# Layer 1's input weights: batch 1 reloads bf16 copies that batch 0 stored, instead of casting them again

### Which function is being tuned?

```python
def odd_mixer(h, w_in, ...):              # layer 1; layer 0 has its own mixer
    z = h @ w_in                          # [2048,1024] @ [1024,2560] per batch row
    su, gc, ca, cb, gd = jnp.split(z, [Wc, 2 * Wc, 2 * Wc + Wd, 2 * Wc + 2 * Wd], axis=-1)
    y = s5_ssm(su, ...)
    ya, yb = jnp.split(y @ glu_w + glu_b, 2, axis=-1)
    ssm_out = ya * jax.nn.sigmoid(yb) * jax.nn.silu(gc)
    conv_out = conformer_conv(ca, cb, dw, ln_g, ln_b, pw) * jax.nn.silu(gd)
    return jnp.concatenate([ssm_out, conv_out], axis=-1) @ w_out

for i in range(2):                        # reference: x is f32 [16, 2048, 1024]
    h = rms_norm(x, pre_norm_g[i])
    y = (even_mixer if i == 0 else odd_mixer)(h, ...)
    x = x + rms_norm(y, post_norm_g[i])
```

### Which lines change?

Batch row 0's tiles are loaded and cast by GpSimd as before; after the second chunk of each, SyncE stores the bf16 tile from its ring buffer to an internal tensor w1b in memory. Batch row 1's tiles (n of 20 and more) are loaded from w1b by SyncE, without a cast; a load waits for the store of what it reads and of what it overwrites. Row 0's loads n = 8 to 19 wait too for the store of the tile that they overwrite. To free a semaphore for the stores, s_hf is merged into s_ini, and the loads of row 0 count on the semaphores of layer 0's weights.

```diff
@@ -316,6 +316,8 @@
             full.append(("wo", 0))
         if it == ("qk", 3, 3, 3):
             full.append(("wo", 1))
+        if it[0] in ("su", "cb", "ca", "gc", "gd") and it[1] == 0 and it[3] == 1:
+            full.append(("w1s", W1_AT[(it[0], it[2])]))
         if it[0] in ("su", "cb", "ca", "gc", "gd") and it[3] == 3 and n1 < 40:
             full.append(("w1", n1))
             n1 += 1
...
@@ -378,6 +380,7 @@
     o_prm = dr("o_prm", [8, 128, 260])
     o_lngb = dr("o_lngb", [128, 64])
     o_taps = dr("o_taps", [32, 128, 640])
+    w1_d = dr("w1b", [20, 128, 1024], "Internal", BF16)
     mix_d = dr("mix", [NB, 8, 128, SEQ], "Internal", BF16)
     su_d = dr("su", [NB, 512, SEQ], "Internal", BF16)
     g_d = dr("g", [NB, 512, SEQ], "Internal", BF16)
...
@@ -507,7 +510,7 @@
         ea = buf[1][:, :].bitcast(F32)
 
         sd_mm, s_cst, s_cstp, s_ini = sem("sd_mm"), sem("s_cst"), sem("s_cstp"), sem("s_ini")
-        s_id, s_hf = sem("s_id"), sem("s_hf")
+        s_id, w1_st = sem("s_id"), sem("w1_st")
         r_free = [sem(f"r_free{i}") for i in range(8)]
         w_ld = [sem(f"w_ld{i}") for i in range(16)]
         x_ld = [sem(f"x_ld{i}") for i in range(3)]
...
@@ -569,9 +572,15 @@
             s = (12 * u + t) % 16
             return s, Wr[:, s * 1024:(s + 1) * 1024].rearrange("p (k n) -> p k n", k=8)
 
-        def wslot_count(u, t):
-            s = (12 * u + t) % 16
+        def wslot_count(u, t, s=None):
+            s = (12 * u + t) % 16 if s is None else s
             return 16 * sum(1 for v in range(u + 1) for r in range(12) if r != 5 and (12 * v + r) % 16 == s and 12 * v + r <= 12 * u + t)
+
+        def w1_ready(e, n):
+            if n < 20:
+                e.wait_ge(w_ld[n % 8], wslot_count(3, 11, n % 8) + 16 * (n // 8 + 1))
+            else:
+                e.wait_ge(w1_ld[n % 8], 16 * sum(m % 8 == n % 8 for m in range(20, n + 1)))
 
         def stores_done(e, b, upto):
             for i in range(4):
...
@@ -829,6 +838,12 @@
                         e.wait_ge(cb_s, 3 * (i + 1))
                         for h in range(2):
                             e.dma_start(out=cs_d[16 * h + 4 * i:16 * h + 4 * i + 4, :, :].rearrange("g p n -> p g n"), in_=cso[i % 2][64 * h:64 * h + 64, :, :]).then_inc(cb_st[i % 2], 16)
+                    elif k == "w1s":
+                        n = it[1]
+                        w1_ready(e, n)
+                        if n:
+                            e.wait_ge(w1_st, 16 * n)
+                        e.dma_start(out=w1_d[n, :, :], in_=w1[n % 8].rearrange("p k n -> p (k n)")).then_inc(w1_st, 16)
                     elif k in ("su", "ca", "gc", "gd"):
                         b, m, c = it[1:]
                         n = GST_ORD[it]
...
@@ -843,6 +858,12 @@
                         e.wait_ge(p_win, 32)
                         e.wait_ge(p_halo, 34)
                         e.dma_start(out=gv2, in_=pre_g[1:2, :].partition_broadcast(128)).then_inc(g_gt, 16)
+                    elif k == "w1" and it[1] >= 20:
+                        n = it[1]
+                        f = n - 8
+                        made(e, (W1_TILES[f % 20][0], f // 20, W1_TILES[f % 20][1], 3))
+                        e.wait_ge(w1_st, 16 * (max(n - 20, min(f, 19)) + 1))
+                        e.dma_start(out=w1[n % 8].rearrange("p k n -> p (k n)"), in_=w1_d[n - 20, :, :]).then_inc(w1_ld[n % 8], 16)
                     elif k == "pL":
                         ch = it[1]
                         if ch == 0:
...
@@ -981,7 +1002,7 @@
                     elif k == "bias":
                         u = it[1]
                         e.wait_ge(q_stm, u + 1)
-                        e.wait_ge(s_ini, 2)
+                        e.wait_ge(s_ini, 6)
                         room(e, it)
                         e.matmul(rb(it)[:, 0:16], lhsT=onesf[:], rhs=statm[:], start=True, stop=True).then_inc(sd_mm, 1)
                     elif k == "gate":
...
@@ -1083,7 +1104,7 @@
                         b, m, c = it[1:]
                         n = 20 * b + W1_AT[(k, m)]
                         if c == 0:
-                            e.wait_ge(w1_ld[n % 8], 16 * (n // 8 + 1))
+                            w1_ready(e, n)
                         if (k, m, c) == ("su", 0, 0):
                             for tt in range(16):
                                 taken(e, ("tr1", b, tt))
...
@@ -1738,12 +1759,12 @@
                 for dst, src in ((e8, cd["e8"]), (trineg, cd["trineg"])):
                     e.dma_start(out=dst[:], in_=src[:, :]).then_inc(s_cstp, 16)
                 e.dma_start(out=poolw[:].rearrange("p g n -> p (g n)"), in_=e_pool_w[:, :]).then_inc(s_cstp, 16)
-                e.memset(half[:, 0:1], -0.5).then_inc(s_hf, 1)
-                e.memset(half[:, 1:2], 0.5).then_inc(s_hf, 1)
-                e.memset(half[:, 2:3], math.pi / 2).then_inc(s_hf, 1)
+                e.memset(half[:, 0:1], -0.5).then_inc(s_ini, 1)
+                e.memset(half[:, 1:2], 0.5).then_inc(s_ini, 1)
+                e.memset(half[:, 2:3], math.pi / 2).then_inc(s_ini, 1)
                 for g in range(2):
                     e.memset(ub[g][:, 0:16], 0.0).then_inc(p_halo, 1)
-                e.wait_ge(s_hf, 3)
+                e.wait_ge(s_ini, 6)
                 lvs = 0
                 for it in SCHED:
                     k = it[0]
...
@@ -1830,16 +1851,15 @@
                         e.tensor_tensor(out=e_sn, in0=e_e, in1=e_sn, op=ALU.mult).then_inc(e_pl, 1)
                         e.wait_ge(e_pl, 2)
                         e.tensor_scalar(out=e_pi, in0=e_sn, scalar1=e_sgn[:, 1:2], scalar2=None, op0=ALU.mult).then_inc(e_pl, 1)
-                    elif k == "w1":
+                    elif k == "w1" and it[1] < 20:
                         n = it[1]
                         if n == 0:
                             e.wait_ge(a_pv, 3 * NS)
                             e.wait_ge(a_out, 24)
                         if n >= 8:
-                            f = n - 8
-                            made(e, (W1_TILES[f % 20][0], f // 20, W1_TILES[f % 20][1], 3))
-                        t = n % 20
-                        e.dma_start(out=w1[n % 8].rearrange("p k n -> p (k n)"), in_=o_w[:, t * 1024:(t + 1) * 1024]).then_inc(w1_ld[n % 8], 16)
+                            made(e, (W1_TILES[n - 8][0], 0, W1_TILES[n - 8][1], 3))
+                            e.wait_ge(w1_st, 16 * (n - 7))
+                        e.dma_start(out=w1[n % 8].rearrange("p k n -> p (k n)"), in_=o_w[:, n * 1024:(n + 1) * 1024]).then_inc(w_ld[n % 8], 16)
                     elif k == "wg":
                         made(e, ("out", 0, 1, 15, 1))
                         e.dma_start(out=gluw.rearrange("p c n -> p (c n)"), in_=o_glu[:, :]).then_inc(t_cv, 16)
```

More of the change, by code:

```diff
@@ L973, in _ @@
                         room(e, it)
-                        e.wait_ge(s_ini, 3)
+                        e.wait_ge(s_ini, 6)
                         for h in range(2):
@@ L1543, in _ @@
                         else:
-                            e.wait_ge(s_ini, 1)
+                            e.wait_ge(s_ini, 6)
                         e.tensor_tensor(out=gm[:], in0=rb(it)[:, 0:128], in1=negmask[:], op=ALU.add).then_inc(r_free[BANK[it]], 1)
```

### What does the profiler show before the change?

The page is one execution under the profiler, slowest core; times in us unless marked ns, Lnnn a source line. Parts: engine busy times, 40 slices in busy tenths (PEclk is TensorE's granted clock), DMA queues, the critical chain, the costliest instruction groups (busy, mean ns, idle before and its releaser), DMA issues.

```text
span 1685.5 us, 26835 instructions; the slowest of 8 cores (1659.1 to 1685.5 us)
## 1 busy us (share of the span) xinstructions
PE 1378.2 (82%) x7672; PEld 648.7 (38%) x7672; DVE 901.6 (53%) x1451; ACT 714.4 (42%) x1174; POOL 439.7 (26%) x526
## 2 busy tenths in 40 slices
PE   2668499959999999868798996857999778875896
PEld 1334244324344443324344343333555334542342
DVE  1465242344545423457467663763567559667643
ACT  2455254447554544447332342651223533326322
POOL 2122133433222334322235432220000400115022
PEclk9899799989999999879799998987999889988998
DMA  9366634483325211475444545769897687897667
GB/s 196 103 132 148 119 71 86 63 158 120 101 76 101 65 48 41 113 210 200 143 107 96 112 111 133 245 190 203 210 217 200 185 231 197 204 217 154 155 106 119
DMA packets 178206, 239.72 MB, mean 142 GB/s; under 512 B 23656, under 2 KB 137064, under 8 KB 177168
## 3 DMA queue, kind: packets, MB, share of 16 engines
q1 hardware_dynamic: 113760, 140.64, 27.7%
q0 software_dynamic: 18736, 51.21, 20.7%
q10 hardware_dynamic: 45568, 46.16, 10.5%
HBM read 186.60 MB, written 82.61 MB: 160 GB/s over the span
## 4 chain that ended last, share of the span: by engine, by line
PE 51%; DMA 13%; DVE 12%; issue 10%; ACT 6%; POOL 3%; SPq 2%; ACTq 2%; DVEq 1%; POOLq 0%
PE pR L947 13%; PE pR L1092 11%; PE pXY L1049 4%; PE pS L1021 4%; PE pR L1072 3%; DMA buf<-g 3%; DMA out<-prep 2%; PE pR L959 2%; DMA buf<-prep 2%; DMA xb<-x 2%; DVE buf L674 2%; PE pZ L1052 1%; PE pS L1026 1%; PE pZ L1092 1%; DMA sn<-snst 1%
## 5 line engine op out<-in xcount | busy, mean ns | idle before, releaser
L947 PE MATMUL pR<-hT,Wr 128*128 128x512 bf16 x1280 | 311.7, 393 | 19.7 <-DVE buf L1469 6.0
L1092 PE MATMUL pR<-hT,buf 128*128 128x512 bf16 x1120 | 272.9, 396 | 25.7 <-DVE t L1642 19.0
L1385 ACT ACTIVATE PTt<-pS,biasb 128x1024 bf16<-128x1024 f32 (+3 forms) x160 | 157.6, 985 | 147.7 <-PE pS L1026 92.4
L947 PEld LDWEIGHTS pR<-hT,Wr 128*128 128x128 bf16 x1280 | 122.2, 101 | 169.4 <-issue 52.8
L1092 PEld LDWEIGHTS pR<-hT,buf 128*128 128x128 bf16 x1120 | 111.1, 101 | 156.9 <-issue 53.4
L1072 PE MATMUL pR<-Wr 128*128 128x512 bf16 x448 | 113.8, 406 | 32.3 <-DVE prep L1593 29.7
L1241 ACT ACTIVATE tb<-pR 128x512 f32<-128x512 f32 x120 | 71.2, 595 | 142.0 <-PE pR L947 67.0
L1813 POOL TENSOR_TENSOR ost<-ost,half 128x1 f32<-128x1 f32 x64 | 38.6, 604 | 334.2 <-DVE ost L1597 309.8
L1777 POOL TENSOR_TENSOR ul<-ul 128x526 f32<-128x526 f32 (+3 forms) x80 | 88.8, 1110 | 138.3 <-ACT ul L1367 107.8
L1405 ACT ACTIVATE prep<-pR 128x512 bf16<-128x512 f32 x94 | 55.8, 594 | 124.6 <-PE pR L1072 96.7
L1049 PE MATMUL pXY<-PTt,buf 128*64 128x512 bf16 (+3 forms) x640 | 92.3, 367 | 12.9 <-ACT PTt L1385 12.8
(11 more groups left out here) (264 smaller groups left out, 2443.0 us busy)
## 6 DMA issues: line engine op xcount, KB each, us to landing
xb<-x SPq DMA_DIRECT2D x64, 512.0 KB, 5.0
out<-prep SPq DMA_DIRECT2D x32, 512.0 KB, 3.2
buf<-cs ACTq DMA_DIRECT2D x128, 128.0 KB, 4.4
Wr<-e_w POOLq DMA_DIRECT2D x40, 256.0 KB, 10.3
buf<-o_w POOLq DMA_DIRECT2D x40, 256.0 KB, 6.1
buf<-mat ACTq DMA_DIRECT2D x64, 160.0 KB, 4.0
buf<-conv ACTq DMA_DIRECT2D x64, 160.0 KB, 5.1
prep<-c_rope SPq DMA_DIRECT2D x16, 512.0 KB, 4.4
```

The lines of the kernel that those rows point to most:

```text
L947: ins = e.matmul(rb(it), lhsT=w[:, q, :], rhs=hT[:, q, c * 512:(c + 1) * 512], start=(q == 0), stop=(q == 7))
L1092: ins = e.matmul(rb(it), lhsT=w1[n % 8][:, q, :], rhs=hT[:, q, c * 512:(c + 1) * 512], start=(q == 0), stop=(q == 7))
L1385: e.activation(out=PT[g % 2][:, :, off:512], in_=pS[:, :].rearrange("p (h t) -> p h t", h=2)[:, :, off:512], func=AF.Exp, scale=scale, bia ...
```

### What were the times without the change?

| | |
|---|---|
| runs, us | 1689.69, 1693.38, 1753.11 (median 1693.38) |
| profiled execution, us | 1687.19, span 1685.5 on the slowest core (core 7) |
| spans of the eight cores, us | 1659.1 to 1685.5 |
| TensorE busy | 1378.2 us, 82% |
| VectorE, ScalarE, GpSimd busy | 53%, 42%, 26% |
| HBM read, written | 186.60 MB, 82.61 MB |

### What happened to the run time?

New time over old: 0.9953, so close to no change.

| | before | after |
|---|---|---|
| runs, median us (22 each) | 1691.24 | 1681.84 |
| ratio | | 0.9953, 95% interval 0.993 to 0.9975 |
| the changed kernel timed a second time (12 runs) | | ratio 0.9983, interval 0.9947 to 1.0019 |
| profiled execution: spans of the eight cores, us | 1659.1 to 1685.5 | 1650.7 to 1671.6 |

The first comparison makes the kernel 0.47% faster, about 8 us; the second gives 0.17% and an interval that includes no change. Their intervals share 0.9947 to 0.9975. In some executions of either kernel part of the chip has a lower granted clock and takes longer; the medians count these and the ratios leave them out.

What follows compares the result with a forecast made beforehand. It took TensorE as busy most of the time in the second batch's projection, never waiting for weight tiles, with DMA traffic what remains. The sum, 3 us less and 1 us more, gave 1691 us, range 1680 to 1700.

Steps and rivals of the forecast that it cites:

- the sum: Whole kernel: 3 us less from shorter waits, 1 us more from the stores, giving 1691 us.
- Nothing direct to gain: Batch 1's layer-1 projection, 1130 to 1362 us: no TensorE wait ends with a weight tile; faster loads alone gain nothing.
- Price of the two kinds of load: 1050 to 1360 us: twelve tiles cost 21 us of engine time cast, 10 by SyncE; about 11 us comes free.
- Where the saved time lands: Batch 1's projection: TensorE's 13.9 us of DMA waits, and transfers delaying VectorE and ScalarE, may shrink; 3 us counted.
- Cost of the stores: Batch 0's projection, 825 to 1050 us: 5.2 MB of stores, 17 us of engine time, cost 0 to 1 us.
- The slower way: SyncE's in-order queue: 40 more transfers each hold up the following gate-buffer store by 0.5 us, reaching TensorE; 1710 us.

### Why was the prediction right, and where its account is incomplete?

The forecast was 1691 us in a range of 1680 to 1700, within 2%; measured were 1681.84 us and a ratio of 0.9953, and 0.9983 when timed again. The forecast took 2 us off 1693.38 us, the median of three runs; 22 runs of the same kernel have 1691.24. The measured median lies 2 us inside the lower end, so that the width of the range holds it and not the sum.

**Main cause.** The change shortens the stage in which batch row 1 is projected beside the state-space work, from 213.7 to 210.5 us (mean of eight cores, two profiles each), because a load without a cast takes about half the DMA engine time of a casting one: in this stage GpSimd's queue fell from 30 to 10 us of all 16 engines' time and SyncE's rose from 52 to 62. With the casting loads put back and the stores kept the stage took 213.7 us; with the bookkeeping alone (one semaphore merged, the tensor declared and unused) 213.6; with uncast loads issued by GpSimd 211.5; with no loads 210.0. The four profiles with casting loads for row 1 and no added transfers lie at 213.4 to 214.0 us, the four without at 210.0 to 211.5. This is the one part of the gain that repeats. A casting load also reads 512 KB instead of 256, and no run separates the conversion from the wider read.

**Nothing direct to gain, right.** The prediction said that TensorE never waits for a weight tile, so that faster loads are worth nothing by themselves. In all ten profiles no wait of TensorE in the two projection stages ends with a weight tile, on any core. Without any loads for row 1 the stage is only 0.5 us shorter than with uncast ones.

**Price of the two kinds of load, right.** It counted 21 us of engine time for twelve casting loads and 10 for plain ones, from the queues' shares and MB. Measured: 20 us less on one queue, 10 more on the other. The Trainium skill, "DMA: Bandwidth & Descriptors", under the rules for kernel authors, says that spreading transfers over issuing engines doesn't help bandwidth, as all run on the same 16 DMA engines. The trace agrees: the uncast loads took about 10 us of engine time from either queue, and the stage 210.5 us by SyncE, 211.5 by GpSimd.

**Where the saved time lands: right for g, not for conv.** g is a result of the projection that is stored and loaded back, conv the convolution's matrices. The prediction expected TensorE's waits for both to shrink a little and counted 3 us, without working that number out; the stage gave 3.2, so the size is luck. Means over eight cores of all TensorE waits for DMA in this stage: 10.2 and 10.6 us before, 7.7 and 8.8 after, about 2 of the 3.2 us. Those for g fell from 3.0 and 3.3 us to 0.7 and 0.5; those for conv (7.2 and 7.2, then 7.0 and 8.4) didn't, nor without any loads for row 1 (7.5).

**Cost of the stores, right, and its margin unused.** It allowed 0 to 1 us against. The stage in which row 0 is projected and its tiles are stored took 321.3 and 320.6 us with the change and 319.5 and 322.8 before. The change also moves eight of row 1's loads in this stage to SyncE, so this pair isn't the stores alone; with the stores and casting loads the stage took 314.6 us, and 321.2 with neither stores nor reloads. No cost of the stores shows. GpSimd waited 10.3 us for stores on the slowest core, and TensorE for none of it.

**The slower way.** It feared that 40 transfers of 256 KB in SyncE's queue would hold up the small stores that free the gate buffers, for 1710 us. TensorE's waits for the gate tile, which VectorE makes, in row 1's stage were 13.8 us in both profiles before, and 13.6 and 13.2 after: there it didn't happen. In row 0's stage, where 20 stores and eight reloads of these 40 run, it isn't excluded. With the same stores and uncast reloads, but the reloads issued by GpSimd, that stage took 314.8 us and these waits 8.6 us (mean of eight cores); with the reloads on SyncE's queue, as in the change, 321.3 and 320.6 us, and 12.4 us of waits in both. The kernel before has 11.7 and 12.8 us of them, so against it nothing was lost.

**What the sum missed.** It ended at 2 us less. The first comparison gave 8 us, of which these runs explain about 3. The rest isn't shown to come from the change: its first profile is shorter in the start (4.8 us) and in the tail (5.1 us), neither of which repeated in its second (815.9 and 312.2 us against 813.1 and 312.2), and the kernel before timed against itself read 1.0025 (0.9991 to 1.0058). The size of the total gain therefore stays open between 0.2 and 0.5%.

### What carries over to other kernels?

A load that nobody waits for can still cost, through the DMA engines that it takes from transfers somebody does wait for. Price it as engine time per MB from the queue rows, and look for the one wait for DMA that ends in the same stretch. Freed engine time pays only until the wait that it shortens is gone: here 10 us freed gave 3.2 us and all but ended the waits for g, the next 10 gave at most 0.5, while 23 us added cost 16. A load that casts from f32 to bf16 took twice the engine time of a load of the stored bf16 tile, whichever queue issued it. When an effect is smaller than the scatter of the whole time, measure the stage between two named instructions, over all cores and at least two executions.

### What did the runs show that was not expected?

**The bend is sharp.** One casting transfer of the same weights more per tile (12 of them in the stage; GpSimd's queue 30 to 53 us) lengthened the stage from 213.7 to 230.0 us, and three more (queue to 105 us) to 295.0. So 23 us of added engine time cost 16 us, the next 51 cost 65. The mean DMA share of the stage (eight cores) was 0.72 without row 1's loads, 0.77 with the change, 0.80 before, 0.83 with one more transfer and 0.84 with three: at the end it hardly rises any more and the stage grows instead. TensorE's waits for g and conv grew from 10.4 to 24.3 and 76.0 us, and a load of g landed after 7.7 and 18.2 us instead of 5.7 (means of the cores' medians). The added transfers wrote to memory and not to the ring, so their price isn't quite a load's.

**The clock falls with the waits.** In the stage with three more transfers per tile the mean granted clock of TensorE (eight cores) was 0.85, against 0.95 before, with 76.0 us of waits for g and conv against 10.4. Busy time rose from 188.4 to 204.3 us for the same matmuls, so an estimated 16 us of the 81 that the stage grew is clock and not waiting.

**Row 0's stage has two lengths.** It took 319.5 to 322.8 us in the profiles of the kernel before, the changed one, the bookkeeping alone and the one without loads, but 314.6, 314.8 and 316.2 us with stores and casting loads, with uncast loads by GpSimd, and with one more transfer per tile (335.6 with three more). The two part in one place. VectorE's first gate tile of the stage was done 127 us after its start in all nine profiles, the sixteenth after 167.1 to 167.5 us in the three short ones and 171.5 to 172.6 in the other six (means of eight cores). From 125 to 180 us the projection's matmuls took 379 ns on average in the short ones and 390 to 400 in the others, and TensorE's waits for the gate tile over the whole stage were 8.1 to 9.3 us against 11.7 to 12.8. In the long ones TensorE thus waits more and its matmuls are slower; which comes first isn't shown. The short stage goes with the 0.9966 that the kernel with stores and casting loads measured, although row 1's stage had gained nothing. It isn't the merged semaphore or the new tensor (321.2 us with those alone). The change itself belongs to the long ones, and the same kernel with its reloads issued by GpSimd to the short ones, at 526.3 us for both projection stages together against 531.8 and 531.1. Its one comparison, 0.9953 (0.9925 to 0.998), doesn't tell it from the change. What sets the length wasn't tried.
